# Taking 35 products of constants out of a two-block transformer kernel

## What was changed

The helper, the constant that it reads and its four calls are removed. The waits, and every other product, stay where they are.

```diff
-            four_consts = rounded[:, 0:4, :].rearrange("p a n -> p (a n)")
-
-            def keep_busy(into, n):
-
-                for _ in range(n):
-                    mm(into, ident_r, four_consts, start=True, stop=True)
-
...
                 if n == 4:
                     pe.wait_ge(sem["group_free"], st["latent"].g0 + 2)
-                    keep_busy(bank[3], 8)
                     for c in range(2):
                         pe.wait_ge(sem["c_sq"], c + 1)
...
                     if n == 0:
                         pe.wait_ge(sem["group_free"], rq.g0 + 4)
-                        keep_busy(bank[4], 8)
                     if s == 0:
                         pe.wait_ge(sem["qk_hi"], 4 * (PAIRS + i) + 4)
...
             up_query(2)
             up_query(3)
-            keep_busy(bank[4], 9)
             up_wait(up_release(st, 0))
             group_var(bank[0], 2, sq_up)
...
             for n in range(HEADS):
-                if n == 0:
-                    keep_busy(bank[3], 10)
                 mla_transpose(n)
```

## What the kernel has to compute

```python
h = rms_norm(x, attn_norm_w[l])
proj = jnp.einsum('bsd,df->bsf', h, w_in[l])
r_q, r_k, r_v, r_g, c_q, c_kv, k_pe = jnp.split(proj, splits, axis=-1)
y_ret = retention_group(r_q, r_k, r_v, r_g, positions, ret_gn_w[l])   # 8 heads, group norm, gate
y_mla = mla_group(c_q, c_kv, k_pe, positions, q_norm_w, w_uq, kv_norm_w, w_ukv)
mixed = jnp.concatenate([y_ret, y_mla], axis=-1)
x = x + jnp.einsum('bsm,md->bsd', mixed, w_out[l])
x = x + conv_ffn(rms_norm(x, ffn_norm_w[l]), ...)
...
# mla_group: q and kv come from normed low-rank projections,
# then softmax attention over 8 heads
q = jnp.einsum('bsr,rf->bsf', rms_norm(c_q, q_norm_w), w_uq)
kv = jnp.einsum('bsr,rf->bsf', rms_norm(c_kv, kv_norm_w), w_ukv)
```

## Where the time went without the edit

| what | value |
|---|---|
| median of 3 runs | 1380.94 us (1379.96 to 1382.77) |
| the profiled execution, its own time | 1382.43 us |
| its span in the profile | 1380.5 us |
| TensorE matmul busy | 1340.6 us (97%) |
| VectorE busy | 1003.4 us (73%) |
| ScalarE busy | 703.8 us (51%) |
| the 35 products of constants, each | 389 ns (median) |
| their first and last start | 806.2 and 917.9 us |

### Profiler output for the unedited kernel

One profiled execution on the slowest core, in us unless ns is written; L12 is line 12 of the kernel. 1 busy time (PEld: TensorE's weight loads), 2 busy tenths in 40 slices (PEclk: granted clock), 3 DMA queues, 4 the chain that ended last, 5 costly groups with the idle time before them and its releaser, 6 DMA issues. The chain is left out here.

```text
span 1380.5 us, 19308 instructions
## 1 busy us (share of the span) xinstructions
PE 1340.6 (97%) x7517; PEld 1167.7 (85%) x7517; DVE 1003.4 (73%) x1249; ACT 703.8 (51%) x979; POOL 100.4 (7%) x75
## 2 busy tenths in 40 slices
PE   8999999998999999999999999989999999999997
PEld 6789888878988989989999887678878888888886
DVE  6898988798879689746749758878467635763663
ACT  4424777684546436534555755668355413441434
POOL 0000000003100392000011000000110000000002
PEclk9999999999999999999999999999999999999999
DMA  9634411157242342322342341310322232222222
GB/s 373 228 137 108 152 61 46 31 190 296 79 174 79 126 180 93 123 92 92 108 168 69 91 139 46 81 34 3 120 92 92 91 122 85 98 92 93 91 69 84
DMA packets 28874, 156.18 MB, mean 113 GB/s; under 512 B 3264, under 2 KB 5824, under 8 KB 15616
## 3 DMA queue, kind: packets, MB, share of 16 engines
q1 hardware_dynamic: 28800, 155.17, 32.6%
HBM read 145.98 MB, written 4.19 MB: 109 GB/s over the span
## 5 line engine op out<-in xcount | busy, mean ns | idle before, releaser
L2014 DVE TENSOR_TENSOR w_lo<-raw,w_hi 128x2048 fp32r<-128x2048 f32 (+3 forms) x135 | 248.8, 1843 | 73.6 <-ACT w_hi L1204 60.6
L1204 ACT ACTIVATE w_hi<-raw 128x2048 fp32r<-128x2048 f32 (+2 forms) x78 | 138.9, 1781 | 92.4 <-PE psum L636 62.7
L636 PE MATMUL psum<-h_hi,w_hi 128*128 128x512 f32 x360 | 92.3, 394 | 1.3 <-DVE w_lo L2014 0.8
L636 PE MATMUL psum<-h_hi,w_lo 128*128 128x512 f32 x360 | 91.1, 391 | 0.0
L636 PE MATMUL psum<-h_lo,w_hi 128*128 128x512 f32 x360 | 90.4, 389 | 0.0
L636 PE MATMUL psum<-xg_hi,w_hi 128*128 128x512 f32 x336 | 83.0, 389 | 0.0
L636 PE MATMUL psum<-xg_hi,w_lo 128*128 128x512 f32 x336 | 83.0, 389 | 0.0
L636 PE MATMUL psum<-xg_lo,w_hi 128*128 128x512 f32 x336 | 83.0, 389 | 0.0
L636 PEld LDWEIGHTS psum<-h_hi,w_hi 128*128 128x128 f32 x360 | 66.0, 188 | 16.3 <-issue 1.8
L636 PEld LDWEIGHTS psum<-h_lo,w_hi 128*128 128x128 f32 x360 | 67.6, 188 | 14.1
L636 PEld LDWEIGHTS psum<-h_hi,w_lo 128*128 128x128 f32 x360 | 67.0, 188 | 13.8
(11 more groups left out here) (469 smaller groups left out, 3234.1 us busy)
## 6 DMA issues: line engine op xcount, KB each, us to landing
raw<-w_ffn_in SPq DMA_DIRECT2D x22, 1024.0 KB, 4.9
raw<-w_up SPq DMA_DIRECT2D x22, 1024.0 KB, 4.9
ada_first<-ada SPq DMA_DIRECT2D x16, 512.0 KB, 8.8
raw<-w_gate SPq DMA_DIRECT2D x8, 1024.0 KB, 5.0
raw<-w_mix_out SPq DMA_DIRECT2D x8, 1024.0 KB, 5.0
raw<-w_ffn_out SPq DMA_DIRECT2D x8, 1024.0 KB, 5.0
raw<-w_down SPq DMA_DIRECT2D x8, 1024.0 KB, 4.9
ada_x<-ada SPq DMA_DIRECT2D x11, 512.0 KB, 5.1
```

The source lines that it names most:

```text
L636: last = mm(ps, w[slot][:, k, t * P:(t + 1) * P], part(xv, k0 + k), start=first, stop=final)
L1204: A(w_hi[slot][:, 0:stage.kc, :], raw[slot][:, 0:stage.kc, :], ACT.Copy).then_inc(sem["w_hi_done"], 1)
L2014: return tt(out_lo, full, high.bitcast(F32), ALU.subtract)
```

## Expected

TensorE was taken to set the pace, sharing the limit with VectorE and ScalarE from 806 to 921 us; 0.8 + 0.9 + 1.5 + 0.6 - 0.2, about +3.6 us, gave 1384.4 us, range 1380.6 to 1388.5.

## Measured

Change in run time: +0.32%.

The kernel became slower: 1385.99 us (median of 14 runs, 1383.65 to 1388.18) against 1381.18 us (14 runs, 1379.21 to 1382.93), a ratio of 1.0032 with a 95% interval of 1.0024 to 1.0040. At 1381 us that ratio is 4.4 us.

What follows compares the result with a forecast made beforehand.

Steps and rivals of the forecast that it cites:

- Nothing was to be won by the removal: In 806 to 921 us: no producer TensorE waits for needs the removed products, so the gain is at most some 0.2 us.
- The lower clock is the mechanism, and not the pause: At the four emptied places: pauses of about 2.8, 1.9, 2.7 and 2.1 us bring half-speed spells, each costing 1.5 us of work.
- The first place: Ahead of the first retention scores: a spell expected after a 2.8 us pause, partly absorbed by busy VectorE, +0.8 us.
- The second place: Ahead of the latent norms' sums: a spell at somewhat better than even chance, its delay passed on fully, +0.9 us.
- The third place: Ahead of a group variance: a spell expected after a 2.7 us pause, its delay passed on fully, +1.5 us.
- The fourth place: Ahead of the first attention transposes: somewhat better than even chance of a spell, partly absorbed by the values' wait, +0.6 us.
- The price per spell, 1.5 us: From the existing 2.10 us pause ahead of 908.93 us: 3 us at half speed follow, costing 1.5 us of work.
- Everything after the stretch keeps the delay: After the stretch from 806 to 921 us: all is TensorE's work and keeps the delay of about 3.6 us.

## Review

### Why the prediction was right, and where its terms were off

The kernel took 1385.99 us, against 1381.18 us before. The four places, in the order in which TensorE comes to them: the first is ahead of the first of a run of retention scores (8 products), the second ahead of the latent norms' sums (8), the third ahead of a group variance (9), the fourth ahead of the first attention transposes (10). A spell is a stretch of time at half clock; a matched length is the time between two instructions that every trace has.

The main cause: with the 35 products gone, TensorE stands still for 2.0 to 3.1 us in each of the four places, and behind such a pause its clock is often halved for 3.4 to 6.9 us: ten times in 16 emptied places of six traces, and never in 16 places that kept their products. Each of the ten spells made its matched length 1.4 to 3.0 us longer, because the work in it is what the following steps wait for (the chain of waits). Two executions of the whole change took 6.74 and 3.94 us longer in this stretch than the kernel before, 5.3 us in the mean of the two, which is near the 4.8 us between the medians of the times. The granted clock of all timed executions agrees: its mean over the whole program was 0.990 to 0.993 in the 14 of the change and 0.993 to 0.997 in 25 of the kernel before.

- **Nothing was to be won by the removal (forecast: at most 0.2 us). Right.** The products held TensorE's queue for about 8 us, but only while it would have waited for VectorE or ScalarE. Where a removed group left no lower clock behind, the matched lengths were those of before: 8.03 us against 8.05 us at the first place, 3.87 us against 3.89 us at the second, 7.26 us against 7.29 us at the third. These lengths leave out the way up to the first scores: from the start of the last group of products ahead of them it took 3.32 to 3.90 us in the four traces with the first eight out, and 3.68 to 4.30 us in the four with them in, 0.3 us less in the mean, which is inside the scatter of either.
- **The lower clock is the mechanism, and not the pause. Right, and now shown.** With the second and third groups alone taken out, TensorE in that trace paused 2.03 us at the second place, the clock stayed at 1.00, and the length was unchanged; in the whole change the pause was 2.04 us, the clock fell, and the same work took 1.68 us longer.
- **The first place: 0.8 us, half of the loss absorbed by a busy VectorE. Mis-sized, and its reason wrong.** When the spell came, the whole 1.58 us passed on. VectorE does run near its limit in a later head (5.74 of 6 us in 840 to 846 us of the kernel before), but behind the first scores it had time to spare: ahead of its work on the next head's scores it stood idle for 1.77 us, where it had been 0.28 us, and began 1.53 us behind the start of those scores in both kernels. The spell, however, came in only one of the four traces with this group taken out.
- **The second place: 0.9 us, as somewhat better than even odds of 1.5 to 1.7 us. Right.** 1.68 and 1.69 us in two traces of four, both of the whole change, and nothing in the two others, both of the kernel with the second and third groups alone taken out.
- **The third place: 1.5 us, taken as nearly sure. Near.** 1.65, 1.68 and 2.96 us in three traces of four; the 2.96 us came from a spell of 6.9 us, the two others from spells of 3.4 us.
- **The fourth place: 0.6 us, partly absorbed by the wait for the values' low part. Mis-sized.** It came in all four traces and cost 1.39, 1.45, 1.80 and 2.20 us. The wait did absorb the slower transposes, but the clock was still low when the next head's scores began, and those stand on the chain. In the whole change the spell lasted 6.8 us, with the first and fourth groups alone taken out 3.5 and 3.4 us.
- **The price per spell, 1.5 us, was taken from a spell that cost the time nothing.** The kernel before has one near 909 us, during attention scores that ScalarE and VectorE hold up anyway. Filling that pause too gave a clock of 1.00 over the whole stretch and a time of 1381.57 us against 1381.77 us (ratio 0.9999, interval 0.9989 to 1.0008). As a measure of how much TensorE loses it served well; it doesn't say what such a spell costs the kernel.
- **Everything after the stretch keeps the delay. Right.** From the second attention head's transposes to the end of the span all eight traces take 455.2 us.

The forecast of 1384.4 us, +3.6 us, thus had the mechanism right, and came near the size partly by luck, with errors that cancel in part: the spell behind the first place was expected more often than it comes, the fourth place was priced too low. By the mean of its four traces each, the places cost 0.4, 0.8, 1.6 and 1.7 us, 4.5 us in all, where the prediction had 0.8, 0.9, 1.5 and 0.6 us, 3.8 us in all.

The Trainium skill, page "TensorE: Matmul & The Clock Gate", section "Part 1: The HAM clock gate", says that the clock has two states, 1.2 and 2.4 GHz, and that what watches TensorE's activity runs free of the kernel's start, so that the point at which the clock rises after the start varies from one execution of a kernel to the next. The traces agree on the two states: the granted clock was 0.50 inside the spells and 1.00 outside, in slices of 1.5 us. On the second they show only that the falls vary too, four spells in one execution of the whole change and two in the other; that the free run is the reason is not shown here.

What stays open: why one pause is followed by a spell and another of the same length is not. Also, the second and third groups alone taken out cost 0.07% and the first and fourth alone 0.10%, together 0.17%, against 0.32% for the whole; their intervals are each about 0.1% wide on either side, so by the times this may be chance, or the spells may be likelier where more pauses stand in a row. The mean granted clocks lean to the second: 0.9949 over 25 executions of the kernel before, 0.9946 and 0.9938 over ten each of these two kernels, and 0.9909 over 14 of the whole change, so that the falls of 0.0003 and 0.0011 come well short of its 0.0040. That clock covers the whole program, with spells that the change doesn't touch, so it doesn't say which place has more of them.

### What to carry to other kernels

Products without a reader cost nothing measurable here where TensorE would only wait, and taking 35 of them out cost 4.4 us: read the pause that they fill, the clock behind such pauses elsewhere in the trace, and whether the work behind it lies on the chain of waits, before taking them out or putting them in. Filling the pause ahead of a spell gains nothing where other engines hold up the work of that spell anyway. And when an effect comes and goes between executions, compare lengths between matched instructions in several traces; one span, or one trace, would have given 4.6 or 1.4 us here for the same change.

### What the runs showed of the hardware

- The same pause in the same program may or may not be followed by the lower clock: 2.45 us with and 2.61 us without, 2.59 us with and 2.65 us without, in two executions of the whole change.
- The spells differed in length, from 3.4 to 6.9 us by the windows' mean clock, and the same place had a short one in one execution and a long one in another (the third place, with 2.96 and 1.68 us lost in two executions of the kernel with the second and third groups alone taken out).
- The ten times with the second and third groups out fell into two groups, 1380.9 to 1381.9 and 1383.6 to 1385.9 us, and the mean granted clock was 0.995 to 0.996 in the faster five and 0.991 to 0.995 in the slower five. That spells behind the emptied places make the two groups is likely but not shown: both traces of this kernel took over 1384 us, and both traces with the first and fourth groups out (1381.47 and 1380.91 us) hold such a spell, of 1.45 and 1.39 us, and still lie in the faster group of that kernel.
